# Sixteen more weight casts ahead of the experts, and an attention pipeline one step deeper

**Profiler page.** One profiled execution on the slowest core, in us unless ns is written; L12 is line 12 of the kernel. 1 busy time (PEld: TensorE's weight loads), 2 busy tenths in 40 slices (PEclk: granted clock), 3 DMA queues, 4 the chain that ended last, 5 costly groups with the idle time before them and its releaser, 6 DMA issues.

```text
span 1528.6 us, 31216 instructions; the slowest of 8 cores (1489.1 to 1528.6 us)
## 1 busy us (share of the span) xinstructions
PE 1137.4 (74%) x10083; PEld 747.2 (49%) x10204; DVE 794.8 (52%) x1492; ACT 608.9 (40%) x1393; POOL 596.8 (39%) x642
## 2 busy tenths in 40 slices
PE   2979999997757777748991797977977987988300
PEld 1545655554434555525671565655655655665200
DVE  1446777774455678865438433433333432442278
ACT  2656667774546797663430121111111211111033
POOL 1225565662322257744244354333334333432100
PEclk9999999999955699869985898998999999999755
DMA  9777677679778668786751399999999999998898
GB/s 188 168 160 151 137 151 150 144 155 148 136 161 187 175 97 155 153 159 214 248 205 44 113 170 222 194 227 232 187 229 228 185 225 223 206 209 181 293 303 333
DMA packets 89160, 284.45 MB, mean 186 GB/s; under 512 B 24064, under 2 KB 58112, under 8 KB 80684
## 3 DMA queue, kind: packets, MB, share of 16 engines
q0 software_dynamic: 31712, 172.57, 58.4%
q1 hardware_dynamic: 57292, 109.89, 22.9%
HBM read 539.76 MB, written 114.82 MB: 428 GB/s over the span
## 4 chain that ended last, share of the span: by engine, by line
PE 41%; DMA 33%; issue 9%; DVE 8%; POOL 4%; ACT 4%; DVEq 0%; POOLq 0%; SPq 0%; ACTq 0%
DMA YT<-arena 19%; PE p_pf L462 11%; DMA KS<-arena 4%; PE p_pf L1855 3%; PE p_pf L1867 3%; DMA out<-arena 3%; PE p_pf L493 2%; PE p_pb L1263 2%; DMA arena<-w_in 2%; PE p_pb L1420 2%; PE p_pf L1878 2%; PE p_pf L1409 2%; PE p_pf L518 1%; PE p_pf L1411 1%; DVE arena L1324 1%
## 5 line engine op out<-in xcount | busy, mean ns | idle before, releaser
L462 PE MATMUL p_pf<-arena 128*128 128x512 bf16 x976 | 232.5, 386 | 13.2 <-DMA arena<-w_in 7.4
L1855 PE MATMUL p_pf<-arena 128*128 128x192 bf16 x2048 | 192.4, 255 | 58.5 <-DVE arena L1983 58.5
L1855 PEld LDWEIGHTS p_pf<-arena 128*128 128x128 bf16 x2048 | 182.2, 101 | 70.5 <-issue 61.9
L1942 ACT ACTIVATE arena<-p_pf 128x192 f32<-128x192 f32 x128 | 42.3, 331 | 282.6 <-PE p_pf L1855 210.7
L462 PEld LDWEIGHTS p_pf<-arena 128*128 128x128 bf16 x1024 | 97.0, 99 | 116.6 <-issue 15.1
L1762 POOL DMA_INDIRECT arena<-ew,arena x30 | 31.1, 1036 | 248.8 <-PE p_pf L1905 240.5
L1324 POOL TENSOR_TENSOR arena<-arena 128x512 bf16<-128x512 bf16 x74 | 90.1, 1219 | 80.2 <-ACT arena L1311 79.4
L1311 ACT ACTIVATE arena<-p_pf,arena 128x1024 bf16<-128x1024 f32 x96 | 105.2, 1113 | 31.5 <-PE p_pf L1230 31.0
L2010 DVE COPY arena<-p_pf 128x512 f32<-128x512 f32 x60 | 39.7, 689 | 140.5 <-DMA YT<-arena 129.2
L1867 PE MATMUL p_pf<-arena 128*128 128x512 bf16 x450 | 109.1, 397 | 3.1 <-issue 2.0
L1263 PE MATMUL p_pb<-arena 128*64 128x128 bf16 (+1 forms) x1280 | 69.4, 252 | 37.9 <-DVE arena L1324 22.3
(11 more groups left out here) (264 smaller groups left out, 2407.1 us busy)
## 6 DMA issues: line engine op xcount, KB each, us to landing
arena<-ew POOLq DMA_DIRECT2D x20, 3072.0 KB, 36.1
WS<-ew POOLq DMA_DIRECT2D x48, 768.0 KB, 9.6
arena<-WS POOLq DMA_DIRECT2D x12, 3072.0 KB, 30.9
arena<-xw SPq DMA_DIRECT2D x48, 512.0 KB, 4.3
arena<-YT SPq DMA_DIRECT2D x16, 1024.0 KB, 11.0
H<-arena SPq DMA_DIRECT2D x16, 512.0 KB, 5.1
arena<-H SPq DMA_DIRECT2D x16, 512.0 KB, 16.1
out<-arena SPq DMA_DIRECT2D x16, 512.0 KB, 9.7
```

The lines of the kernel that those rows point to most:

```text
L462: ins = e.matmul(t[:, 0:c1 - c0], lhsT=xnT[i % 2][:, c, :], rhs=wtile[c0][:, c, :], start=(c == 0), stop=(c == 7))
L1855: ins = e.matmul(pf[u % 3][:, t * 256:t * 256 + CAP], lhsT=w[:, c, fc * 128:(fc + 1) * 128], rhs=xT[ex % 2][:, c, :], start=(c == 0), stop ...
L1942: e.activation(out=sgb[q % 2][:, 0:CAP], in_=pf[u % 3][:, 0:CAP], func=AF.Silu).then_inc(a_sl, 1)
```

**Old kernel.**

| | before |
|---|---|
| median of 3 runs | 1528.37 us (1524.8 to 1551.81) |
| the profiled execution, its own time | 1530.17 us |
| its span (core 0, the slowest) | 1528.6 us |
| spans of the eight cores | 1489.1 to 1528.6 us |
| PE / DVE / ACT / POOL busy | 1137.4 / 794.8 / 608.9 / 596.8 us |
| DMA YT<-arena, share of the chain that ended last | 19% |
| idle of the sums' matmuls (L1263), in all 96 items | 37.9 us, 22.3 of it until VectorE's mask |
| bf16 expert loads / loads with a cast / casts to WS | 12 / 20 / 48 |

**Task.**

```python
u = rmsnorm(h); proj = u @ w_in                      # 3104 columns
gla = bidirectional gated linear attention(4 heads, chunks)
att = merge over ((128, 1), (512, 4), (2048, 16)) of banded attention(8 heads of 64, window, dilation)
h = h + concat(gla, att) @ w_out
u = rmsnorm(h)
group = argmax(u @ wg); two best of the 8 experts in the group; weights = softmax
h = h + sum_k weight_k * (silu(u @ w_gate[e]) * (u @ w_up[e])) @ w_down[e]     # 32 experts, D_FF 512
out = rmsnorm(h)
```

**Modification.** Sixteen experts are cast ahead instead of twelve (64 casts instead of 48): 36 instead of 27 casts in A, most of them during the own tiles, 5 in G, 17 instead of 16 in B, 6 in C behind the load of expert 2. The attention gets two pairs of score banks, four banks for sums and five exponential buffers, and its sums run three items behind the scores. The router's token weights are computed after the tables, one product goes from VectorE to GpSimd, the last turned copies of ScalarE come earlier, and the barrier before M is gone.

```diff
-    PRE = (0, 1, 2, 3, 7, 10, 13, 16, 19, 22, 25, 28)
-    CAST_A = tuple(range(5, 32))
+    PRE = (0, 1, 2, 3, 5, 8, 10, 12, 15, 17, 19, 21, 24, 26, 28, 30)
+    CAST_A = tuple(sorted([4, 5, 6, 7] + list(range(8, 24)) + [n + 0.5 for n in range(8, 24) if n % 4 != 3] + [25, 27, 29, 31]))
     CAST_G = (2, 5, 8, 11, 13)
-    CAST_B = tuple(range(1, 48, 3))
+    CAST_B = tuple(range(1, 48, 3)) + (47,)
...
-        NP = 6
+        NP = 10
...
-        puz = [v[:, :].bitcast(F32) for v in pb]
+        puz = [pf[4], pf[5]] + [v[:, :].bitcast(F32) for v in pb]
...
-                if n > 2:
-                    e.wait_ge(a_ex, n - 2)
+                if n > 1:
+                    e.wait_ge(a_ex, n - 1)
...
-                if n > 1:
-                    if by_dve(n - 2):
-                        e.wait_ge(d_acc, ACC[n - 2][0])
+                if n > 3:
+                    if by_dve(n - 4):
+                        e.wait_ge(d_acc, ACC[n - 4][0])
...
-            for n in range(NIT + 2):
+            for n in range(NIT + 3):
                 if n < NIT:
                     scores(n)
-                if n > 1:
-                    sums(n - 2)
+                if n > 2:
+                    sums(n - 3)
...
-            for n in range(NIT + 1):
+            for n in range(NIT + 2):
                 if n < NIT:
                     mask(e, n, 0, 1 if by_pool(n) else 2, d_mk)
-                if n > 0 and by_dve(n - 1):
-                    add(n - 1)
+                if n > 1 and by_dve(n - 2):
+                    add(n - 2)
...
         def pool_C(e):
-            e.wait_ge(c_pre, 16 * NCB)
-            e.wait_ge(p_U, NIT)
-            load_expert(e, 0)
             for tb in range(4):
                 normalized(e, tb, True, pl_mk)
+                if tb == 0:
+                    e.wait_ge(c_pre, 16 * NCA)
+                    e.wait_ge(p_U, NIT)
+                    load_expert(e, 0)
...
-            load_expert(e, 2)
-            e.memset(wovr[1], 0.0).then_inc(pl_ov, 1)
             e.wait_ge(pl_u2, NTO)
             for b in range(NU):
                 e.wait_ge(st_u2[b], 16 * len(range(b, NTO, NU)))
+            load_expert(e, 2)
+            for m in range(NCB, NCC):
+                cast(e, m, c_cast)
+            e.memset(wovr[1], 0.0).then_inc(pl_ov, 1)
...
+            e.wait_ge(d_op, 1)
+            e.tensor_tensor(out=rhs_t[:, :, 0, :], in0=r_eq, in1=trib[:, 574:606].unsqueeze(2).broadcast_to([128, 2 * NTO, NCL]), op=ALU.mult).then_inc(pl_ov, 1)
...
                 if ex + NBUF < NEXP:
+                    if ex + NBUF == LATE:
+                        e.wait_ge(c_cast, CAST0 + 16 * (NCC - NCA))
                     load_expert(e, ex + NBUF)
...
-            gate(e, "pe", 1)
             pe_M(e)
-            gate(e, "pe", 2)
+            gate(e, "pe", 1)
```

More of the change, by code:

```diff
@@ L219, in build_program @@
         assert V4 <= K0 and K1 <= VE
-        NP = 6
-        pex2 = [sb("pex%d" % i, [128, 1024], BF16) for i in range(NP // 2)]
+        NP = 10
+        pex2 = [sb("pex%d" % i, [128, 1024], BF16) for i in range(3)]
+        AR.off = MC + 512 + 2048
+        pex2 += [sb("pex%d" % i, [128, 1024], BF16) for i in range(3, NP // 2)]
+        assert AR.off <= M0
         pex = [pex2[i // 2][:, i % 2 * 512:i % 2 * 512 + 512] for i in range(NP)]
@@ L224, in build_program @@
         kq += [sb("kq%d" % i, [128, 2, 512], BF16) for i in range(2, 4)]
-        AR.off = VE + NP * 256
+        AR.off = VE + 6 * 256
         mgA = sb("mgA", [128, 8, 4, 128], BF16)
@@ L342, in build_program @@
         c_sp, c_pool, c_win, c_dve = sem("c_sp"), sem("c_pool"), sem("c_win"), sem("c_dve")
+        c_cast, CAST0 = c_win, 48
         c_pre, c_n1, c_late, c_band = sem("c_pre"), sem("c_n1"), sem("c_late"), sem("c_band")
@@ L767, in build_program @@
         NCA, NCG, NCB = len(CAST_A), len(CAST_A) + len(CAST_G), len(CAST_A) + len(CAST_G) + len(CAST_B)
+        NCC = 4 * len(PRE)
+        LATE = next(x for x in PRE if 4 * PRE.index(x) + 4 > NCA)
+        assert LATE > NBUF
         def cast(e, m, done):
@@ L819, in pool_A @@
                     kv = qk32[n % 2][:, 2:4, :].rearrange("p c t -> p (c t)").unsqueeze(1)
+                    for m in range(NCA):
+                        if CAST_A[m] == n + 0.5:
+                            cast(e, m, c_pre)
                     e.wait_ge(a_qk, n + 1)
@@ L1055, in pool_G @@
                 if k in CAST_G:
-                    cast(e, NCA + CAST_G.index(k), c_pre)
+                    cast(e, NCA + CAST_G.index(k), c_cast)
                 e.wait_ge(a_sig, k + 1)
@@ L1223, in scores @@
                     e.wait_ge(d_kq, NTW // 2 + (u + 1 if u < 8 else 8))
-                if n > 2:
-                    e.wait_ge(a_ex, n - 2)
+                if n > 1:
+                    e.wait_ge(a_ex, n - 1)
                 else:
-                    e.wait_ge(d_mix, NTO - 2 + n)
+                    e.wait_ge(d_mix, NTO - 2 + 2 * n)
                 for (k, q0, nq, c0) in (SEG16 if units[u][0] == 16 else SEG):
                     for hh in range(2):
-                        ins = e.matmul(pf[2 * ((n + 1) % 3) + hh][:, c0:c0 + 128 * nq], lhsT=keys(u, k, hh * 64, pr), rhs=queries(u, q0, nq, hh * 64, pr),
+                        ins = e.matmul(pf[2 * ((n + 1) % 2) + hh][:, c0:c0 + 128 * nq], lhsT=keys(u, k, hh * 64, pr), rhs=queries(u, q0, nq, hh * 64, pr),
                                        start=True, stop=True)
@@ L1238, in sums @@
                     e.wait_ge(ld_v[0], 64)
+                    e.wait_ge(d_mix, NTO)
+                if n == 2:
                     e.wait_ge(*TRFREE[-1])
@@ L1250, in sums @@
                     e.wait_ge(pl_mk, MKC[n][1])
-                if n > 1:
-                    if by_dve(n - 2):
-                        e.wait_ge(d_acc, ACC[n - 2][0])
+                if n > 3:
+                    if by_dve(n - 4):
+                        e.wait_ge(d_acc, ACC[n - 4][0])
                     else:
-                        e.wait_ge(a_acc, ACC[n - 2][1])
+                        e.wait_ge(a_acc, ACC[n - 4][1])
                 seg = SEG16 if d == 16 else SEG
@@ L1260, in sums @@
                         for hh in range(2):
-                            t = puz[n % 2][hh * 64:(hh + 1) * 64, z * 256:(z + 1) * 256]
+                            t = puz[n % 4][hh * 64:(hh + 1) * 64, z * 256:(z + 1) * 256]
                             h = 2 * pr + hh if z == 0 else 8
@@ L1309, in act_B @@
                     e.wait_ge(p_U, n - NP // 2 + 1)
+                if n == 3:
+                    e.wait_ge(a_ms, 3 * NTO)
                 e.wait_ge(p_S, n + 1)
-                e.activation(out=pex2[n % (NP // 2)], in_=pf2[(n + 1) % 3][:, :], func=AF.Exp, bias=negc, scale=0.125).then_inc(a_ex, 1)
-                if n > 1 and not by_dve(n - 2):
-                    m = n - 2
+                e.activation(out=pex2[n % (NP // 2)], in_=pf2[(n + 1) % 2][:, :], func=AF.Exp, bias=negc, scale=0.125).then_inc(a_ex, 1)
+                if n > 2 and not by_dve(n - 3):
+                    m = n - 3
                     u, pr = SEQ[m]
                     e.wait_ge(p_U, m + 1)
-                    e.activation(out=acc1[:, :, pr, :, 64 * u:64 * u + 64], in_=puz[m % 2].rearrange("p (z r n) -> p z r n", z=2, r=4), func=AF.Copy).then_inc(a_acc, 1)
+                    e.activation(out=acc1[:, :, pr, :, 64 * u:64 * u + 64], in_=puz[m % 4].rearrange("p (z r n) -> p z r n", z=2, r=4), func=AF.Copy).then_inc(a_acc, 1)
         def mask(e, n, h0, h1, done):
@@ L1335, in add @@
                 if d == 1:
-                    e.tensor_copy(out=acc1[:, :, pr, :, 64 * u:64 * u + 64], in_=puz[n % 2].rearrange("p (z r n) -> p z r n", z=2, r=4)).then_inc(d_acc, 1)
+                    e.tensor_copy(out=acc1[:, :, pr, :, 64 * u:64 * u + 64], in_=puz[n % 4].rearrange("p (z r n) -> p z r n", z=2, r=4)).then_inc(d_acc, 1)
                     return
@@ L1340, in add @@
                     dst = acc[:, :, pr, n0:n0 + 256]
-                    src = puz[n % 2].rearrange("p (z n) -> p z n", z=2)
+                    src = puz[n % 4].rearrange("p (z n) -> p z n", z=2)
                 else:
                     dst = acc16[:, :, pr, a, b:b + 2, :]
-                    src = puz[n % 2].rearrange("p (z s m) -> p z s m", z=2, s=2)
+                    src = puz[n % 4].rearrange("p (z s m) -> p z s m", z=2, s=2)
                 e.tensor_tensor(out=dst, in0=src, in1=dst, op=ALU.add).then_inc(d_acc, 1)
-            for n in range(NIT + 1):
+            for n in range(NIT + 2):
                 if n < NIT:
                     mask(e, n, 0, 1 if by_pool(n) else 2, d_mk)
-                if n > 0 and by_dve(n - 1):
-                    add(n - 1)
+                if n > 1 and by_dve(n - 2):
+                    add(n - 2)
         def pool_B(e):
@@ L1354, in pool_B @@
                 if n % 2 == 1 and n // 2 in CAST_B:
-                    cast(e, NCG + CAST_B.index(n // 2), c_pre)
+                    cast(e, NCG + CAST_B.index(n // 2), c_cast)
```

(59 more changed lines are left out.)

**After the run.** Change in run time: +1.2%.

The changed kernel takes 1.0115 times the time before, 95% interval [1.007, 1.016]: some 18 us slower, where 42 us faster were forecast. Its runs in this ratio took 1541.09, 1544.81 and 1548.58 us, those of the kernel before 1524.80, 1528.37 and 1528.57 us.

What follows compares the result with a forecast made beforehand. The prediction took the expert stage to be bound by its DMA transfers. Its terms, 1528 - 34 (experts) + 3 (late cast) - 6 (routing, barrier) - 5 (attention), gave 1,486 us, range 1,461 to 1,514 with 8 in 10.

Steps and rivals of the forecast that it cites:

- The expert stage is bound by its transfers, and a converted expert saves 8 to 9.6 us there.: Expert stage: DMA engines busy 1.00; four more converted experts at 8 to 9 us each, up to 9.6: minus 34 us.
- The extra casts fit into the projections, at 4 to 5 us of all engines each, since DMA is busy for 0.68 only.: Projections: nine more casts at some 4 to 5 us of all engines each fit beside DMA busy 0.68; no time added.
- The strongest way to the other side: Projections: denser casts delay x loads and stores, 12 extra at 4.5 us, some 50 us; about 1,535 us; slower 0.04.
- The cast at the end of the attention costs 3 us.: End of the attention: one cast stands before the output weights in the queue: plus 3 us.
- Routing and barrier bring 6 us.: Routing: VectorE's serial path loses one product and ten small steps, some 4 us, and the barrier goes: together minus 6 us.
- The attention brings 5 us.: Attention: sums wait less for masks, VectorE nearly full, two score pairs tie PE closer to ScalarE: minus 5 us.

**Why the prediction was wrong.**

The main cause of the loss: the projections have no room for nine more casts (DMAs that turn 1.5 MB of float32 weights into 768 KB of bf16). The projections end at 457.2 us instead of 409.7, +47.5 us, more than the 39.8 us that the expert stage gains. With the bytes of twelve of the 36 casts there taken away and their issues kept, they end at 404.5 us and the whole is faster than before (ratio 0.983 [0.967, 0.998]).

- **The expert stage is bound by its transfers, and a converted expert saves 8 to 9.6 us there.** Right, and a little more: the stage fell from 573.5 to 533.7 us, 10 us for each of four experts. With the twelve experts of before put back and everything else as changed it is 570.2 us. VectorE's waits for the result stores in 900 to 1400 us fell from 122.7 to 40.3 us on core 0, from 113 to 47 us in the median of the eight cores.
- **The extra casts fit into the projections, at 4 to 5 us of all engines each, since DMA is busy for 0.68 only.** This is the step that failed: a term put at nothing measured +47.5 us. The trace before had a higher price: seven casts took 39.3% of 100 us, 5.6 us each, and in the crowd eleven took 68.6%, 6.2 us each. And the sum was not done for the stretch where the casts were put, the sixteen tiles of the core's own tokens (own tiles). At some 13.7 us a tile they are 219 us. Twelve more casts are 67 us at 5.6 us each, or 0.31 of that, and 0.68 + 0.31 is 0.99, which leaves nothing; at 6.2 us each they are 74 us or 0.34, more than is there. Moving the second casts to the tiles of the neighbours' tokens behind them (halo tiles) gave the own tiles back (PE 100.00 us in 100) and lost nearly the same at the end (454.4 us); the engines had been busy for 0.82 there with one cast a tile. Four store buffers instead of two brought VectorE's waits for stores from 63.3 to 14.8 us and gained 8 us only, with DMA at 0.99 and ScalarE waiting 59.8 us for x. Halved and spread casts were no better, 469.5 us.
- **The strongest way to the other side** was just this, casts that delay loads of x and stores, come back as some 50 us and make the time about 1,535 us. The mechanism and its size were right (47.5 us; the runs took 1541 to 1549 us); it was given too little chance.
- **The cast at the end of the attention costs 3 us.** Same sign, too small. The stretch from the last sum of the attention to the first one-hot row of the tables grew by 9.0 us; without that cast it was 5.5 us shorter and the output weights landed in 16.5 to 18.3 us instead of 19.6 to 25.4. The other 3.5 us are in the routing, next. With all the casts of before the stretch was 165.8 us, against 166.4.
- **Routing and barrier bring 6 us.** They did not. VectorE's serial path from its products over the router's scores to the first one-hot row takes 37.2 us instead of 34.0, and from there to the first expert it is 18.8 us, before 18.7. The ten small steps did leave the path, and the step from tables to first gather is 1.8 us shorter (5.0 to 3.2). But a copy of 128x32 elements on the path takes 4.77 us, where it took 0.18 us before. It ends 0.04 us behind a memset of GpSimd, as one of the ten small steps did before (2.65 us); the memset now stands behind the issue of the six casts made among the tables (2.96 us), and with the casts of before the copy takes 1.81 us and the path 34.3 us. And the product that went to GpSimd did not free VectorE. Before, VectorE took 0.74 and 2.22 us for the two products; now the one that it kept runs beside GpSimd's and takes 4.07 us. Timelines, core 0 (start, us, engine, line):

Kernel before:

```profile
837.55 0.74 DVE L1618 TENSOR_SCALAR arena<-arena 128x1984 bf16<-128x1984 bf16 x1
838.20 2.22 DVE L1619 TENSOR_TENSOR arena<-arena 128x1984 bf16<-128x1984 bf16 x1
```

Changed kernel:

```profile
868.54 4.07 DVE L1641 TENSOR_SCALAR arena<-arena 128x1984 bf16<-128x1984 bf16 x1
868.58 3.49 POOL L1743 TENSOR_TENSOR arena<-arena 128x1984 bf16<-128x1984 bf16 x1 [12.95 <-DVE arena L1639]
```

- **The attention brings 5 us.** Half of it: the attention fell by 2.3 us, by 3.6 with the old casts. On core 0 VectorE's waits for sums fell from 14.7 to 8.3 us, but its masks now take 811 ns instead of 724 on average (in the median of the eight cores 859 instead of 749), some 8 us for the 96 items, so most of what the deeper pipeline freed was spent by the engine that was nearly full already. That these masks slow each other with GpSimd's is an inference; no run isolated it.

The account of a cast: where the engines' time has run out, the bytes of each of the twelve extra ones cost 4.5 us in the projections, and each of the sixteen new ones returns 39.8 / 16 = 2.5 us in the expert stage.

**What to carry to other kernels.**

Before work is moved into a stage with "idle" DMA, divide the queue's share by the number of its transfers to get the engines' time for one, and sum for the very tiles where it is put, not for the stage; here a DMA share of 0.68 left 0.32 x 13.7 = 4.4 us of a tile, less than one more cast of 5.6 us. In this kernel converting weights ahead pays only where the engines have that time free (one cast a tile left PE at 98.53 to 100 us in 100), because a cast takes more of the engines' time than it later returns. Look also at what the issuing engine does behind the issues: here its memset moved back by 3 us and held VectorE. And when a deeper buffer removes a wait but the share goes to 0.99, look at the bytes and not at the next buffer.

**What the runs showed of the hardware that was not expected.**

- The engines' time for a cast of 768 KB written (1.5 MB read) grows with the crowd: 33.6% of 100 us for eight casts (4.2 us each) where the second casts stood elsewhere, 5.6 us before, 6.2 us in the changed kernel, 7.2 us (79.0% for eleven) with the deeper store buffers. What the core wrote in that stretch stayed at 142 to 152 GB/s in these and the other runs. Whether the limit is this core's engines or memory shared with other cores is open; it wasn't tried.
- A bf16 product of 128x1984 with one tensor input on VectorE took 0.74 us alone and 4.07 us when it began 0.04 us ahead of a 3.49 us product of GpSimd; both ended within 0.6 us of each other. The Trainium skill, "SBUF — State Buffer", section "Who interferes with whom", says that such VectorE instructions can contend with GpSimd for a shared port pair and that the one that comes second waits for the whole instruction. The trace agrees in the size of the delay (3.3 us against GpSimd's 3.49 us), but not in the order: VectorE's product is recorded 0.04 us ahead of GpSimd's and is the one held up.
- A small step of VectorE ended 0.03 to 0.04 us behind a GpSimd memset of 128x12288 bf16 (10.4 us) in three kernels: 2.65 us for a tensor_scalar of 128x16, 1.81 and 4.77 us for a copy of 128x32 that took 0.18 us with no memset beside it. Products and reductions of 128x128 beside the same kind of memset took 0.29 us each and were not held.
